# Layer-0 Fourier mixer of a two-layer encoder: channel transform in the projection weights, halves summed ahead of the projection, a second fold by a reversal matmul

## The edit

Stage 1 takes 8 groups of four tiles: two own tiles and the two tiles of the other half that stand at mirrored positions, because the host now lays the other half out in reverse order (its first position stays first). VectorE adds and subtracts the transposed normed tiles, and the Fourier projection runs on sums and differences, half as many tiles, with weights into which the channel transform has been multiplied on the chip (`fold_wz`: 260 cosine columns, 252 sine columns). The norm of a group is split: the statistics at the head of the group before, the scaling and the transposes in its middle, through two buffers. A matmul with a reversal matrix mirrors one projected tile so that VectorE can fold it with another. Stage 2 has no VectorE folds and no channel transform; it multiplies 8 folded tiles per chunk, with one-row matmuls for the unpaired positions and a four-column product for the four middle channels. Its tables are eight transfers of 1 MB through four buffers. The missing half of the channels is moved into `w_out`, whose Fourier rows are built by four VectorE additions in the last four of the 16 attention iterations. One more (key tile, query block) per head takes the near-bias path.

```diff
+    wzT_d = din("wzT", [512, D])
+    wfo_d = din("wfo", [2, 512, D])
+    dft_d = din("dft", [4, 2, 1024, 512], BF16)
+    rowt_d = din("rowt", [1, 4, 512], BF16)
+    cheb_d = din("cheb", [128, 128], BF16)
+    jrev_d = din("jrev", [128, 128], BF16)
     wown_d = din("wown", [128, 4, 1152])
-    woth_d = din("woth", [128, 4, 2, 512])
+    woth_d = din("woth", [128, 4, 3, 512])
...
+        hnT = [view(8 * i, [128, 8, 512], BF16) for i in range(2)]
+        xt = [view(16 + 8 * i, [128, 2, 1024], F32) for i in range(3)]
+        eoT = [view(40 + 4 * i, [128, 2, 8, 128], BF16) for i in range(2)]
+        gvec = view(48, [128, 1024], F32)
+        raw = [view(52 + i, [128, 512], BF16) for i in range(4)]
+        hn = view(56, [128, 2, 1024], BF16)
+        rowb = view(60, [128, 516], BF16)
+        rowd = view(61.25, [128, 516], BF16)
+        cheb = view(62.5, [128, 128], BF16)
+        jrev = view(62.75, [128, 128], BF16)
+        Zf = view(146, [128, 16, 516], BF16)
+        wzT = view(146, [128, 4, 1024], BF16)
+        wq_s = view(162.25, [128, 8, 512], BF16)
+        wk_s = view(170.25, [128, 8, 512], BF16)
+        wv_s = view(178.25, [128, 8, 512], BF16)
+        Wzp = view(186.25, [128, 8, 512], BF16)
...
+        k.op("dve", lambda: nc.vector.memset(rowb, 0.0), writes=[rowB])
...
+        for nm, dst, c0 in (("k", wk_s, 1024), ("q", wq_s, 512), ("v", wv_s, 1536)):
+            k.dma("pool", dst, w_in_d[:, c0:c0 + 512].rearrange("(k p) c -> p k c", p=128), writes=[wB[nm]])
+            if nm == "k":
+                k.dma("pool", wzT, wzT_d.rearrange("(g p) d -> p g d", p=128), writes=[wzTB])
...
+        pairs = [(8, 9)] + [(8 - g, 9 + g) for g in range(1, 7)] + [(0, 1)]
...
         def normA(g):
+            st = stat_set()
+            for t in range(4):
+                sumsq(st, t, xt[(2 * g + t // 2) % 3][:, t % 2, :], [xtB[(2 * g + t // 2) % 3]])
+            normY[g] = (st, newton(st, 4, 1.0 / D))
+
+        def apply_tr(g):
+            st, Y = normY.pop(g)
             sl = g % 2
-            s3 = g % 3
-            for t in range(2):
+            for t in range(4):
+                k.op("dve", lambda: nc.vector.scalar_tensor_tensor(out=hn[:, t % 2, :], in0=xt[(2 * g + t // 2) % 3][:, t % 2, :], scalar=Y[:, t:t + 1], in1=gvec, op0=ALU.mult, op1=ALU.mult),
+                     reads=[xtB[(2 * g + t // 2) % 3], st[4], gvecB], writes=[hnB[t % 2]])
...
+        load_x(0, fine=True)
+        k.dma("sp", cheb, cheb_d, writes=[constB])
+        k.dma("sp", jrev, jrev_d, writes=[constB], waw=False)
+        load_x(1, fine=True)
         load_x(2)
         normA(0)
-        normA(1)
-        transA(0)
-        for g in range(16):
-            own = g < 8
+        apply_tr(0)
+        load_x(3)
+        load_x(4)
...
+        def fold_wz():
+            for kk in range(8):
+                bi = next_bank()
+                bk = bank(bi)
+                k.group("pe", [(lambda g=g: nc.tensor.matmul(bk[:, g * 128:(g + 1) * 128], lhsT=wzT[:, g, kk * 128:(kk + 1) * 128], rhs=cheb, start=True, stop=True))
+                               for g in range(4)], reads=[wzTB, constB], writes=[bankB[bi]])
+                bg = bk.rearrange("p (g c) -> p g c", g=4)
+                evac(Wzp[:, kk, 0:256].rearrange("p (g c) -> p g c", g=4), bg[:, :, 0:64], [bankB[bi]], [WzpB], n=256)
+                evac(Wzp[:, kk, 256:260], bg[:, :, 64], [bankB[bi]], [WzpB], n=4)
+                evac(Wzp[:, kk, 260:512].rearrange("p (g c) -> p g c", g=4), bg[:, :, 65:128], [bankB[bi]], [WzpB], n=252)
...
+            a1, a2 = pairs[g]
             sl = g % 2
-            if g + 3 < 16:
-                load_x(g + 3)
-            if g + 2 < 16:
-                normA(g + 2)
             hT = hnT[sl]
             hTB = hnTB[sl]
-            for which in ("k", "q"):
-                if which == "q" and not own:
-                    continue
-                for h in range(4):
-                    c0 = (1024 if which == "k" else 512) + h * 128
+            if g + 1 < 8:
+                normA(g + 1)
+            for t in range(2):
+                k.op("dve", lambda: nc.vector.tensor_tensor(out=eoT[t][:, 0], in0=hT[:, :, t * 128:(t + 1) * 128], in1=hT[:, :, 256 + t * 128:384 + t * 128], op=ALU.add),
+                     reads=[hTB[t], hTB[2 + t]], writes=[eoB[t][0]])
+                k.op("dve", lambda: nc.vector.tensor_tensor(out=eoT[t][:, 1], in0=hT[:, :, t * 128:(t + 1) * 128], in1=hT[:, :, 256 + t * 128:384 + t * 128], op=ALU.subtract),
+                     reads=[hTB[t], hTB[2 + t]], writes=[eoB[t][1]])
+            for h in range(4):
+                bi = next_bank()
+                bk = bank(bi)
+                k.group("pe", [(lambda kk=kk: nc.tensor.matmul(bk, lhsT=wk_s[:, kk, h * 128:(h + 1) * 128], rhs=hT[:, kk, :], start=(kk == 0), stop=(kk == 7)))
+                               for kk in range(8)], reads=[wB["k"]] + hTB, writes=[bankB[bi]])
+                kv = KT[:, h, :].rearrange("p (f t c) -> p f t c", f=2, t=16)[:, :, a1:a2 + 1:a2 - a1, :]
+                evac(kv, bk.rearrange("p (f t c) -> p f t c", f=2, t=2), [bankB[bi]], [KTB[h][g]])
+            if g == 0:
+                fold_wz()
+                for zb in ZfB:
+                    zb.r = dict(carry_of([wzTB]))
+                k.op("dve", lambda: nc.vector.memset(Zf[:, :, 260:264], 0.0), writes=ZfB)
+            for h in range(4):
+                bi = next_bank()
+                bk = bank(bi, 256)
+                k.group("pe", [(lambda kk=kk: nc.tensor.matmul(bk, lhsT=wq_s[:, kk, h * 128:(h + 1) * 128], rhs=hT[:, kk, 0:256], start=(kk == 0), stop=(kk == 7)))
+                               for kk in range(8)], reads=[wB["q"]] + hTB[0:2], writes=[bankB[bi]])
+                qv = QT[:, h, :].rearrange("p (t c) -> p t c", t=16)[:, a1:a2 + 1:a2 - a1, :]
+                evac(qv, bk.rearrange("p (t c) -> p t c", t=2), [bankB[bi]], [QTB[g]], scale=0.125, n=256)
+            if g + 1 < 8:
+                apply_tr(g + 1)
+            for n in (2 * g + 5, 2 * g + 6):
+                if n < 16:
+                    load_x(n)
+            for t in range(4):
+                tile = (a1, a2, 16 + a1, 16 + a2)[t]
+                bi = next_bank()
+                bk = bank(bi)
+                k.group("pe", [(lambda kk=kk: nc.tensor.matmul(bk, lhsT=hT[:, kk, t * 128:(t + 1) * 128], rhs=wv_s[:, kk, :], start=(kk == 0), stop=(kk == 7)))
+                               for kk in range(8)], reads=[wB["v"], hTB[t]], writes=[bankB[bi]])
+                evac(Vaug[:, tile, :, 0:128], bk.rearrange("p (h e) -> p h e", h=4), [bankB[bi]], [VB[tile]])
+            for t in range(2):
+                a = (a1, a2)[t]
+                if a >= 8:
+                    rs_ = (a - 8) % 3
+                else:
+                    rs_ = 3
+                raw_slot[a] = rs_
+                bi = next_bank()
+                bk = bank(bi)
+                fns = [(lambda kk=kk: nc.tensor.matmul(bk[:, 0:260], lhsT=eoT[t][:, 0, kk, :], rhs=Wzp[:, kk, 0:260], start=(kk == 0), stop=(kk == 7), skip_group_check=True)) for kk in range(8)]
+                fns += [(lambda kk=kk: nc.tensor.matmul(bk[:, 260:512], lhsT=eoT[t][:, 1, kk, :], rhs=Wzp[:, kk, 260:512], start=False, stop=(kk == 7), skip_group_check=True)) for kk in range(8)]
+                k.group("pe", fns, reads=[WzpB] + eoB[t], writes=[bankB[bi]])
+                evac(raw[rs_], bk, [bankB[bi]], [rawB[rs_]])
+                if a == 8:
+                    k.op("dve", lambda: nc.vector.tensor_copy(out=rowb[0:1, 0:260], in_=raw[rs_][0:1, 0:260]), reads=[rawB[rs_]], writes=[rowB])
+                    k.op("dve", lambda: nc.vector.tensor_copy(out=rowb[0:1, 264:516], in_=raw[rs_][0:1, 260:512]), reads=[rawB[rs_]], writes=[rowB])
+                if a == 0:
                     bi = next_bank()
-                    bk = bank(bi, 256)
-                    k.group("pe", [(lambda kk=kk: nc.tensor.matmul(bk, lhsT=w_in[:, kk, c0:c0 + 128], rhs=hT[:, kk, :], start=(kk == 0), stop=(kk == 7)))
-                                   for kk in range(8)], reads=[w_inB[2 if which == "k" else 1]] + hTB, writes=[bankB[bi]])
-                    if which == "k":
-                        evac(KT[:, h, g * 256:(g + 1) * 256], bk, [bankB[bi]], [KTB[h][g]], n=256)
-                    else:
-                        evac(QT[:, h, g * 256:(g + 1) * 256], bk, [bankB[bi]], [QTB[h][g]], scale=0.125, n=256)
-            if g + 1 < 16:
-                transA(g + 1)
-            for t in range(2):
-                tile = g * 2 + t
-                for which in ("z", "v"):
-                    c0 = 0 if which == "z" else 1536
+                    bk0 = bank(bi)[0:1, 0:260]
+                    k.group("pe", [(lambda kk=kk: nc.tensor.matmul(bk0, lhsT=eoT[t][:, 1, kk, 0:1], rhs=Wzp[:, kk, 0:260], start=(kk == 0), stop=(kk == 7))) for kk in range(8)],
+                            reads=[WzpB, eoB[t][1]], writes=[bankB[bi]])
```

(173 more changed lines are left out.)

133 lines of the change are left out of this document (18 added, 115 removed).

## The computation

```python
def fourier_mix(z):                      # z: (4, 4096, 512)
    zg = z.astype(jnp.float32).reshape(b, s, 4, 128)
    f = jnp.fft.fftn(zg, axes=(1, 3), norm='ortho').real
    return f.reshape(b, s, 512).astype(z.dtype)

def even_mixer(h, w_in, w_out, rel_table, lambdas, subln_g, lam_init):
    z = h @ w_in                         # (b, s, 2048)
    zf, zq, zk, zv = z[..., :512], z[..., 512:1024], z[..., 1024:1536], z[..., 1536:]
    f = fourier_mix(zf)
    ...
    a = diff_attention(q, k, v, rel_table, lam, lam_init, subln_g)
    return jnp.concatenate([f, a], axis=-1) @ w_out
```

## The kernel as it stood

| | before |
|---|---|
| median of 3 runs | 2197.13 us (2196.43 to 2197.31) |
| span of the profiled execution | 2190.8 us |
| time of all cores in it | 2185.5 to 2190.8 us |
| TensorE busy | 2004.6 us, 92% |
| VectorE busy | 820.1 us, 37% |
| ScalarE busy | 928.8 us, 42% |
| DMA, mean | 127.21 MB, 58 GB/s |

### One profiled run, no edit

How to read it: one execution, slowest core, us unless ns; L and a number is a source line. 1 busy time by engine, 2 the same in 40 slices (tenths; PEclk the granted TensorE clock), 3 DMA queues, 4 the chain that set the end, 5 groups by cost and what they waited for, 6 DMA issues and landing times.

```text
span 2190.8 us, 37517 instructions; the slowest of 8 cores (2185.5 to 2190.8 us)
## 1 busy us (share of the span) xinstructions
PE 2004.6 (92%) x13064; PEld 1050.3 (48%) x13064; DVE 820.1 (37%) x2016; ACT 928.8 (42%) x1261; POOL 140.0 (6%) x164
## 2 busy tenths in 40 slices
PE   2999999888888888888999999998999999999998
PEld 1666544555555555554444444444444444444443
DVE  3456522444445453544322221223274512222246
ACT  2334205888889889851411011111665411001121
POOL 0000000000000000001121001000012221001100
PEclk9999999999999999999999999999999999999999
DMA  9112154000002000014888126571001588206622
GB/s 205 59 59 78 40 155 120 3 2 2 1 2 40 1 2 2 1 44 127 111 115 107 18 30 76 69 116 30 1 1 30 71 115 116 36 11 75 76 71 106
DMA packets 128084, 127.21 MB, mean 58 GB/s; under 512 B 5280, under 2 KB 103968, under 8 KB 127904
## 3 DMA queue, kind: packets, MB, share of 16 engines
q0 software_dynamic: 108256, 70.26, 23.9%
q1 hardware_dynamic: 19648, 54.54, 8.1%
HBM read 186.66 MB, written 8.39 MB: 89 GB/s over the span
## 4 chain that ended last, share of the span: by engine, by line
PE 80%; DVE 7%; issue 5%; ACT 4%; DMA 3%; DVEq 0%; ACTq 0%; POOL 0%; SPq 0%; POOLq 0%
PE psum L795 14%; PE psum L797 14%; PE psum L815 13%; PE psum L613 11%; PE psum L567 7%; PE psum L421 4%; ACT arena L601 3%; PE psum L718 3%; PE psum L962 3%; PE psum L954 3%; DMA arena<-w_in 2%; PE psum L488 2%; PE psum L489 2%; PE psum L905 2%; DVE arena L599 1%
## 5 line engine op out<-in xcount | busy, mean ns | idle before, releaser
L593 ACT ACTIVATE arena<-psum,arena 128x1024 bf16<-128x1024 f32 x416 | 425.0, 1170 | 24.7 <-PE psum L568 24.2
L613 PE MATMUL psum<-arena 128*128 128x129 bf16 x4096 | 332.8, 225 | 62.2 <-ACT arena L601 45.4
L795 PE MATMUL psum<-arena 128*128 128x512 bf16 x1408 | 332.6, 379 | 2.1 <-DVE arena L206 2.1
L613 PEld LDWEIGHTS psum<-arena 128*128 128x128 bf16 x4096 | 242.5, 100 | 189.8 <-issue 189.8
L797 PE MATMUL psum<-arena 128*128 128x512 bf16 x1408 | 332.6, 379 | 0.0
L801 ACT ACTIVATE arena<-psum 128x512 f32<-128x512 f32 x176 | 105.0, 598 | 496.0 <-PE psum L795 490.0
L815 PE MATMUL psum<-arena 128*128 128x512 bf16 x1408 | 306.8, 379 | 0.0
L802 DVE TENSOR_TENSOR arena<-psum,arena 128x512 bf16<-128x512 f32 x176 | 121.4, 691 | 460.9 <-PE psum L797 455.0
L567 PE MATMUL psum<-arena 64*128 64x512 bf16 x512 | 198.4, 388 | 27.8 <-ACT arena L593 7.5
L795 PEld LDWEIGHTS psum<-arena 128*128 128x128 bf16 x1408 | 137.5, 98 | 167.4 <-issue 2.2
L797 PEld LDWEIGHTS psum<-arena 128*128 128x128 bf16 x1408 | 137.8, 98 | 166.1
(11 more groups left out here) (89 smaller groups left out, 1696.8 us busy)
## 6 DMA issues: line engine op xcount, KB each, us to landing
arena<-w_0 POOLq DMA_DIRECT2D x44, 512.0 KB, 7.7
arena<-w_1 POOLq DMA_DIRECT2D x44, 512.0 KB, 8.1
arena<-x SPq DMA_DIRECT2D x16, 1024.0 KB, 5.0
arena<-dftm SPq DMA_DIRECT2D x48, 256.0 KB, 4.4
arena<-x SPq DMA_DIRECT2D x16, 512.0 KB, 3.6
out<-arena SPq DMA_DIRECT2D x16, 512.0 KB, 2.7
arena<-w_0 POOLq DMA_DIRECT2D x22, 256.0 KB, 9.5
arena<-w_1 POOLq DMA_DIRECT2D x22, 256.0 KB, 10.0
```

The costliest lines, as they stand in the source:

```text
L593: k.op("act", lambda: nc.scalar.activation(out=Pb[pb], in_=Lq[i], func=AF.Exp, bias=arg, scale=1.0), reads=[LB[i], bconstB], writes=[PB[pb]])
L613: fns.append(lambda m=m, qt=qt, bnk=bnk, j=j: nc.tensor.matmul(Obank[:, bnk, j * 129:(j + 1) * 129], lhsT=Pb[pb][:, m * 512 + qt * 128:m * ...
L795: k.group("pe", [(lambda kk=kk: nc.tensor.matmul(bank(b1), lhsT=w13[sl][:, 0, kk, jj * 128:(jj + 1) * 128], rhs=hnT_[:, kk, ts], start=(kk ...
```

## A guess before measuring

TensorE was taken to bound both stages; minus 53 us (Fourier stage), plus 32 (projections), plus 6 (attention) gave 15 us faster, 2182 us, range 2148 to 2208, with chances 0.73 faster, 0.08 same, 0.19 slower.

## Timing with the edit

Change in run time: +0.71%.

The change made the kernel slower by 0.7%: 2211.51 and 2214.66 us, against 2197 us before. The ratio is 1.0071, with a 95% interval of 1.0049 to 1.0092. (Four of its six runs and two of the six of before were disturbed by a lower clock on a whole die; they are left out.)

What follows compares the result with a forecast made beforehand.

Steps and rivals of the forecast that it cites:

- projections 32 us longer: Projections: seven groups lose 70 us against 22 won; since the old loop had gaps too, put at 32 us longer.
- Fourier stage 53 us shorter: Fourier stage: 416 matmuls become 176, opening VectorE folds go; put at 50 us where it was 103.
- attention 6 us longer: Attention: four more near tiles and four additions into the output weights, together about 6 us.
- 23 us of matmuls in a group: Projections: minus 22 us of TensorE work in all, leaving about 23 us in each of 8 groups.
- the group of 33 us: Projections: with TensorE waiting for the norm, a group lasts 33 us; seven of them lose 70 us.
- Idle time: Projections: TensorE gaps of 10 us in each group, waiting for scalings; the last three scalings leave 3.7 us of it.
- The first scaling: Projections: squares, small operations, additions, copies and first scaling end at 16.6 us; TensorE comes to the transposes after 10.4.
- adverse case: Gaps lower TensorE's clock below 0.98 and table transfers arrive slower than 198 GB/s; 10 us each, time 2202 us.
- 48 us lost to 32: Projections: 70 us lost against 22 won, lowered to 32 us longer because the old loop had some gaps.
- the 42 of the tables: Fourier stage: 8 MB of tables start only behind the barrier and take 42 us at 198 GB/s.

## Review

### Why the prediction was wrong

The prediction was 2182 us, 15 us faster, from three terms for one core: projections 32 us longer, Fourier stage 53 us shorter, attention 6 us longer. The kernel became about 16 us slower. Each term missed to the same side. The largest miss of the sum is the Fourier stage, 14 us too good. A second one of about the same size is in no term: a pair of cores that runs a stretch at 0.81 of the clock.

The main cause of the outcome, the loss that eats the gain of the Fourier stage, is that the norm no longer runs ahead of TensorE: the transposes wait for scalings issued just in time, and TensorE's clock sinks around these waits. With the norm moved a group ahead again, with two more tile buffers for it and nothing else changed, the kernel took 2139.5 us, 2.6% less than before the change, while the changed kernel is 0.7% above it: 72 us between the two. A group of the projections took 32 to 36 us, and 23.2 with the norm ahead. Some 13 to 15 of the 72 us are the pair of cores, which the norm-ahead run did not have.

- **Projections: 32 us longer forecast, 39 us measured on the mean core, 34.5 on cores 2, 3, 6 and 7, which have no stretch at 0.81 there, 46 on core 4, the slowest (end at 264.8 us before, 311.0 after).** The work was counted rightly: 23 us of matmuls in a group were forecast, and 23.2 us is what a group takes once it waits for nothing. That VectorE's program order makes TensorE wait was right too, and so was the group of 33 us, which took 32 to 33 on core 7. The step that failed is how this was made up, and the agreement of the total is luck. Idle time was put at 10 us a group; the trace shows 5.6 on core 7 and 4.5 on core 4. The first scaling was to end 16.6 us after the head of the group (the pieces named for it add up to 15.8); on core 7 it ended after 13.4, mostly because ScalarE began its squares 1.7 us before the group's first K matmul and the additions took 2.4 us, not 3.2. The rest is clock: on core 4 a group lost 12.4 us in all. The transposes ran at the 1.2 GHz level (1.03 us for eight instead of 0.45), V began at 0.43 us a matmul instead of 0.216, and the granted clock was 0.72 to 0.75 over whole groups of core 4. Keeping TensorE busy in the waits, with the waits left as they were, brought the kernel to 2186.4 us: 24 us less than the changed kernel, of which 11 to 12 are the clock around the waits (11.6 us up to attention on cores 2, 3, 6 and 7) and the rest the pair. With the idle time alone the projections ended 23 us later than before on these cores, where 32 was forecast. The Trainium skill, page "TensorE: Matmul & The Clock Gate", Part 1, says that the array's default is half rate and that activity releases it; the trace agrees in both levels. The prediction had the clock as its adverse case, at 10 us, the right size, but outside the sum. How it came from 48 us lost to 32, by gaps of the old loop, it did not work out.
- **Fourier stage: 53 us shorter forecast, 38.8 measured.** The matmuls went as counted, from 90.6 to 42.6 us between the first and the last (41 on six cores, 48 on the pair at 0.81). The stage was put at 50 us, the 42 of the tables at 198 GB/s and 8 more, with the matmuls inside. It took 63. The transfers did take some 42 us on core 4, with rates up to 318 GB/s and pauses. What was mis-sized is what stands ahead of them and behind them: from the last V matmul to the first Fourier matmul 16.4 us pass on the mean core, where 6.4 did before. On core 4 it is 17.4: 5.5 us of the last group's Fourier projection and reversal, which now come behind V, 3 us of waiting for VectorE's last additions and 0.5 to the first table's request, and 8.2 until that table is there. It is one transfer of 1 MB that must be there whole, together with three others; before, with pieces of 256 KB, the first matmul came 4.5 us after the first request. Then the 41 us of matmuls run, and 3.7 us more to attention. No run tried smaller first transfers, so the 8.2 us are a wait read from the trace, not a gain shown.
- **Attention: 6 us longer forecast, 10.3 measured.** Four more tiles with the near bias and the four additions were put at 6 us together, by their number. What counts is mostly where the tiles stand. Eight of them now stand alone between tiles with a constant bias, and TensorE loses 1.26 us at one by the timeline; in a row a further one costs 0.2 to 0.45. With four in the row in place of these eight, attention took 581.7 us instead of 594.5. The four additions cost 1.3 us.
- **The core that sets the time.** The prediction worked with one core for all. In the changed kernel's trace cores 4 and 5 ran stretches of the projections at a granted clock of 0.81 with TensorE fully busy, and ended them 12 to 15 us after the other pair of their die; cores 0 and 1 had 0.81 after them, from 281 us through the Fourier stage. The slowest core took 2210.0 us, the fastest 2188.3, against 5 us of spread before. In the two variants of the kernel that had a late pair in some runs and none in others, it made 13 to 15 us: 2198 against 2185 us with the near tiles as before, 2210 against 2195.5 without the additions into the output weights (means). Both runs of the changed kernel that are compared had such a pair. Without one it would take about 2197 to 2200 us, an estimate from these numbers: as long as before, and still not faster.

The sum on the mean core is then: projections 39 us longer, Fourier stage 39 us shorter, attention 10 us longer. A pair of cores at 0.81 adds the rest of the 16 us. On cores 2, 3, 6 and 7 it is 34.5 longer, 41 shorter and 10 longer, 3 to 4 us in all.

What stays open is why a pair of cores is granted 0.81. The just-in-time norm is not needed for it: with the norm ahead and the near tiles as before, on another chip, one pair had it in the trace and one pair was late in all four runs, and kept the kernel at 2155.3 us where in the trace the other six cores ended by 2132. On the chip of the other four variants, though, none of the seven runs compared with the norm ahead or with the waits filled had a late pair, against seven of the thirteen of the two variants with the waits; whether the waits make it more frequent there is not shown.

### What to carry to other kernels

When a change makes groups larger or removes buffers, write down for each engine in program order what has to be done before the next engine's first instruction; VectorE can be idle half of the time and still be what TensorE waits for. Repeated waits in TensorE can cost more than their length: here two waits of together 4.5 to 5.6 us a group were followed by transposes and V matmuls at half rate, and this clock was 11 to 12 us of the kernel. When a stage's matmuls are halved, price what stands ahead of its first matmul as a term of its own beside them, the first transfer included, and price exceptional tiles by where they stand, not by their number alone. Look at all cores before the sum of one is taken for the kernel's time.

### What the runs showed of the hardware

- In a group of 36 us on core 4 TensorE waited 2.15 us, ran 2.1 us of transposes, waited 2.35 us and ran 2.1 us again. The second 16 transposes ran at the 1.2 GHz level in each of the seven groups that have them, the first 16 wholly in some and partly in others. V's matmuls behind them began at 0.43 us.
- A granted clock of 0.81 with matmuls of 512 columns every 0.268 us (8.31 us for 31), in K and Q of each group of core 4 from 118 to 270 us, on two neighbouring cores only: in the same stretch of 8.5 us (153 to 161.5) the other two of the die had 1.00. With the norm ahead and the near tiles as before, cores 0 and 1 had 0.81 from 60 to 235 us, the other six 0.97 to 0.98. The Trainium skill, page "TensorE: Matmul & The Clock Gate", Part 1, in its note on the peak-current limiter, names a third state of 13/16, which is 81.2%, and says it takes the whole die. The value agrees; the extent does not, in these two traces. The kernel before ran its projections at 1.00 on all cores.
- The eight transfers of 1 MB, the first four issued together, landed after 10.4 us in the median, while pieces of 256 KB had landed after 4.4.
